# Mixer A's attention in a two-layer encoder trunk: values and evictions at later points, two banks for scores, one for both heads' outputs

### What is the reference?

```python
D_MODEL, SEQ, DEPTH, CHUNK, HEAD_DIM = 2048, 512, 2, 64, 64   # 16 heads of mixer A, 16 of mixer B
def hybrid_layer(x, norm_g, w_in, rel_bias, sinks, w_out, cos, sin):
    h = rmsnorm(x, norm_g)
    proj = jnp.einsum('bsd,de->bse', h, w_in)          # one projection for both mixers
    aq, ak, av, ag, bq, bk, bv, bg = jnp.split(proj, SPLITS, axis=-1)
    ya = chunk_relbias_attention(aq, ak, av, rel_bias) * silu(ag)
    yb = swa_sink_gqa(rope(bq), rope(bk), bv, sinks) * silu(bg)
    y = jnp.einsum('bse,ed->bsd', jnp.concatenate([ya, yb], axis=-1), w_out)
    return x + y                                        # after the last layer a final rmsnorm
```

### Which lines change?

Values of the two heads are computed at points 8 and 14 in place of 7 and 13, ScalarE copies half of a head's output at the same points behind its other work, and VectorE adds the halves at points 12 and 15. Both heads' outputs lie in one bank, `ps_o[0]`; the last key tile is two matmuls of 128 columns, accumulated like the others, in place of one of 256 columns into the other bank, so that the four small additions that joined them fall away. `ps_o[1]` becomes the second bank of mixer A's scores. ScalarE normalises a row of probabilities at the start of the next point, VectorE does the low part of the next weights ahead of the low part of the probabilities, and the eviction of a unit's second pair (`take_pair` with pair 1) moves from the unit's end into the first point of the next unit. The key's split moves by one point.

```diff
--- before.py
+++ after.py
...
 TURN_A = tuple(p + 2 for p in SCORES_A)
-PV_A = (7, 13)
+PV_A = (8, 14)
+HALF_OUT_AT = (8, 14)
+SUM_HALVES_AT = (12, 15)
 TANH_AT, TURN_V_AT, GATE_AT = 3, 4, 5
-HI_Q_AT, LO_Q_AT, HI_K_AT, LO_K_AT = 10, 11, 11, 12
+HI_Q_AT, LO_Q_AT, HI_K_AT, LO_K_AT = 10, 11, 12, 13
...
         q_b = arena[:, 0:Q_B].rearrange("p (r n h c) -> p r n h c", r=2, n=SEQ // CHUNK, h=2)
...
         o_half = sem("o_half")
         o_sum = sem("o_sum")
...
         in_w1, in_w2 = t_sw, t_cos
+
+        def score_bank(e):
+            return ps_o[1] if e % 2 else ps_s[0]
...
                     pe.wait_ge(k_done, v + 1)
-                if e >= 1:
-                    pe.wait_ge(biased, e0 + e)
+                if e >= 2:
+                    pe.wait_ge(biased, e0 + (e - 1))
                 n = (i + 1) * P
-                dst = ps_s[0][:, 0:n]
+                dst = score_bank(e)[:, 0:n]
                 qs = q_st[:, h, i * P:(i + 1) * P]
...
-                    both = ps_s[0][:, 0:2 * P].rearrange("p (w c) -> p w c", w=2)
+                    both = score_bank(e)[:, 0:2 * P].rearrange("p (w c) -> p w c", w=2)
                     pe.matmul(both, qs, k_st[:, :, h, 0:P], start=True, stop=True).then_inc(s_done, 1)
...
                 pe.wait_ge(pt_done, e0 + (h + 1) * QT)
-                for kt in range(QT - 1):
+                for kt in range(QT):
                     for part in (pt_hi, pt_lo):
-                        pe.matmul(ps_o[h][:, kt * P:SEQ], a_v[:, kt, h * P:(h + 1) * P],
-                                  part[:, kt * (PT_STEP + P):kt * PT_STEP + SEQ],
-                                  start=(kt == 0 and part is pt_hi), stop=(kt == QT - 2 and part is pt_lo))
-
-                pe.matmul(ps_o[1 - h][:, 0:2 * P].rearrange("p (w c) -> p w c", w=2), a_v[:, QT - 1, h * P:(h + 1) * P],
-                          pt_last, start=True, stop=True).then_inc(o_done, 1)
+                        mm = pe.matmul(ps_o[0][:, kt * P:SEQ], a_v[:, kt, h * P:(h + 1) * P],
+                                       part[:, kt * (PT_STEP + P):kt * PT_STEP + SEQ],
+                                       start=(kt == 0 and part is pt_hi), stop=(kt == QT - 1 and part is pt_lo))
+                mm.then_inc(o_done, 1)
...
                 for s in range(4):
-                    wait_bank(T, s)
+                    if s > 1:
+                        wait_bank(T, s)
                     for pt in range(PTS):
...
-            def softmax_a(e0, e, other):
-                n = (e % QT + 1) * P
-                row = probs[:, e % 2, 0:n]
+            def exp_a(e0, e):
+                row = probs[:, e % 2, 0:(e % QT + 1) * P]
                 act.wait_ge(biased, e0 + (e + 1))
...
                                      accum_out=psum_e[:, e % 2, 0:1]).then_inc(exp_done, 1)
-                other()
+
+            def normalise_a(e0, e):
+                row = probs[:, e % 2, 0:(e % QT + 1) * P]
                 act.wait_ge(rden_done, e0 + (e + 1))
...
                 act.wait_ge(o_done, g * 2 + (h + 1))
-                copy(t_ot[64 * h:64 * h + 64, :], ps_o[h][64 - 64 * h:128 - 64 * h, :]).then_inc(o_half, 1)
+                copy(t_ot[64 * h:64 * h + 64, :], ps_o[0][64 - 64 * h:128 - 64 * h, :]).then_inc(o_half, 1)
...
                 g, v, e0 = att
+                if p - 1 in SCORES_A:
+                    normalise_a(e0, SCORES_A.index(p - 1))
                 if p in TURN_A:
                     hi_p(g, e0, TURN_A.index(p))
-                if p in PV_A:
-                    half_out(g, PV_A.index(p))
                 if p in SCORES_A:
-                    softmax_a(e0, SCORES_A.index(p), other)
-                else:
-                    other()
+                    exp_a(e0, SCORES_A.index(p))
+                other()
+                if p in HALF_OUT_AT:
+                    half_out(g, HALF_OUT_AT.index(p))
...
                 if kind == "b":
-                    if p == HI_K_AT:
+                    if p == 11:
                         hi_k(lambda: act.wait_ge(rope_done, L * ROPES + 1))
...
                     low_part = probs[:, e % 2, P:2 * P]
-                    nc.vector.tensor_tensor(low_part, ps_s[0][:, P:2 * P], bias, ALU.add).then_inc(low_biased, 1)
+                    nc.vector.tensor_tensor(low_part, score_bank(e)[:, P:2 * P], bias, ALU.add).then_inc(low_biased, 1)
                     dve.wait_ge(low_biased, v2 + (e // QT + 1))
...
                 nc.vector.tensor_tensor_reduce(
-                    out=probs[:, e % 2, 0:n], in0=ps_s[0][:, 0:n], in1=bias,
+                    out=probs[:, e % 2, 0:n], in0=score_bank(e)[:, 0:n], in1=bias,
                     scale=-1.0, scalar=LOWEST, op0=ALU.add, op1=ALU.min,
...
-            def sum_halves(g, h, tile, k):
+            def sum_halves(g, h, tile):
...
                 dve.wait_ge(o_half, g * 2 + (h + 1))
-                rows, other = slice(64 * h, 64 * h + 64), slice(64 - 64 * h, 128 - 64 * h)
-                nc.vector.tensor_tensor(xy_rows(rows, tile), ps_o[h][rows, :], t_ot[rows, :], ALU.add).then_inc(o_join, 1)
-
-                y = xy_rows(rows, tile)[:, SEQ - P:SEQ]
-                parts = [ps_o[1 - h][half, w * P:(w + 1) * P] for half in (rows, other) for w in range(2)]
-                for n, part in enumerate(parts):
-                    dve.wait_ge(o_join, (k + h) * 4 + (n + 1))
-                    nc.vector.tensor_tensor(y, part, y, ALU.add).then_inc(o_join if n < 3 else o_sum, 1)
+                rows = slice(64 * h, 64 * h + 64)
+                nc.vector.tensor_tensor(xy_rows(rows, tile), ps_o[0][rows, :], t_ot[rows, :], ALU.add).then_inc(o_sum, 1)
...
                     bias_a(v, L * PAIRS + ab, e0, SCORES_A.index(p))
+                other()
                 if p in TURN_A:
                     lo_p(e0, TURN_A.index(p))
-                if p in PV_A:
-                    h = PV_A.index(p)
-                    sum_halves(g, h, tile, (L * PAIRS + ab) * 2)
+                if p in SCORES_A:
+                    invert(e0, SCORES_A.index(p))
+                if p in SUM_HALVES_AT:
+                    h = SUM_HALVES_AT.index(p)
+                    sum_halves(g, h, tile)
                     if h == 1:
                         gated(g, tile)
-                other()
-                if p in SCORES_A:
-                    invert(e0, SCORES_A.index(p))
...
                         take(T, 1, t_q)
-                    if p == LO_K_AT:
+                    if p == 12:
                         lo_k(L * V_LAYER + PAIRS)
...
-            def unit_sums(T, L, u, att, ab, g, v):
+            def unit_sums(T, L, u, att, ab, g, v, first=False, last=False):
...
                     def other():
-                        if isinstance(u, int) and p + LO_AHEAD >= 16:
+                        if last and p + LO_AHEAD >= 16:
                             lo_next(tile0(L) + A_SLOTS, p + LO_AHEAD - 16)
...
                             lo_in(T, p + LO_AHEAD)
-                    if p == PV_A[0]:
+                    if p == SUM_HALVES_AT[0]:
                         dve.wait_ge(y_kept, L * (16 * (PAIRS - 2)) + u * 16)
...
                     attend(att, p, L, ab, Y_STAGE, other)
+                    if p == 0 and not first:
+                        take_pair(T - 4, L, u - 1, 1, ((t_graw, 0.5), (t_v, 1.0)))
                     if p == TURN_V_AT:
...
                         lo_k(v)
-                take_pair(T, L, u, 1, ((t_graw, 0.5), (t_v, 1.0)))
...
                         attend(att, p, L, ab, ab, lambda: split_w(T, s + 1, pt))
+                        if p == 0:
+                            take_pair(T - 4, L, PAIRS - 1, 1, ((t_graw, 0.5), (t_v, 1.0)))
                         if p == TURN_V_AT:
...
                     carry_wait(dve)
-                with dve.Fori(1, PAIRS - 1) as u:
+                unit_sums(T + 4, L, 1, att_a(L, 0), 0, pair_a(L, 1), L * V_LAYER + 1, first=True)
+                with dve.Fori(2, PAIRS - 1) as u:
                     unit_sums(T + u * 4, L, u, att_a(L, u - 1), u - 1, pair_a(L, u), L * V_LAYER + u)
                 u = PAIRS - 1
-                unit_sums(T + u * 4, L, u, att_a(L, u - 1), u - 1, pair_a(L, u), L * V_LAYER + u)
+                unit_sums(T + u * 4, L, u, att_a(L, u - 1), u - 1, pair_a(L, u), L * V_LAYER + u, last=True)
                 unit(T + A_SLOTS, L, att_a(L, PAIRS - 1), PAIRS - 1, ("b", None, None))
```

More of the change, by code:

```diff
@@ L191, in trunk @@
         pt_lo = arena[:, 2 * SEQ + PT_A:2 * SEQ + 2 * PT_A]
-        pt_last = arena[:, 2 * SEQ:2 * SEQ + 2 * PT_A].rearrange("p (w c) -> p w c", w=2)[:, :, PT_A - P:PT_A]
         q_b = arena[:, 0:Q_B].rearrange("p (r n h c) -> p r n h c", r=2, n=SEQ // CHUNK, h=2)
@@ L279, in trunk @@
         o_half = sem("o_half")
-        o_join = sem("o_join")
         o_sum = sem("o_sum")
```

### What did one profiled run look like?

One profiled execution on the slowest core, in us unless ns is written; L12 is line 12 of the kernel. 1 busy time (PEld: TensorE's weight loads), 2 busy tenths in 40 slices (PEclk: granted clock), 3 DMA queues, 4 the chain that ended last, 5 costly groups with the idle time before them and its releaser, 6 DMA issues.

```text
span 1678.6 us, 28680 instructions
## 1 busy us (share of the span) xinstructions
PE 1613.9 (96%) x9257; PEld 1404.2 (84%) x9257; DVE 1279.6 (76%) x2747; ACT 935.3 (56%) x1969; POOL 386.4 (23%) x554
## 2 busy tenths in 40 slices
PE   8999999999999999999999999999999999999997
PEld 7888888888778888899987888888887888888997
DVE  7777777877677787888877777777776777788875
ACT  7656555565456665533465556655564566664333
POOL 1632332334022210000054332332321221000000
PEclk9999999999999999999999999999999999999999
DMA  6232333223422322344432322333324223233343
GB/s 229 79 94 76 98 97 101 87 81 95 158 91 90 103 97 91 109 157 153 158 112 72 104 90 80 96 94 99 94 80 162 88 93 115 76 113 107 129 142 113
DMA packets 77509, 180.67 MB, mean 108 GB/s; under 512 B 9408, under 2 KB 13792, under 8 KB 70640
## 3 DMA queue, kind: packets, MB, share of 16 engines
q1 hardware_dynamic: 76960, 178.99, 32.4%
q10 hardware_dynamic: 432, 0.55, 0.1%
q0 software_dynamic: 32, 0.08, 0.0%
HBM read 163.25 MB, written 11.62 MB: 104 GB/s over the span
## 4 chain that ended last, share of the span: by engine, by line
PE 48%; issue 29%; POOL 15%; DVE 4%; ACT 2%; POOLq 1%; DMA 0%; DVEq 0%; SPq 0%; ACTq 0%
PE ps_proj L711 9%; PE ps_proj L712 9%; PE ps_proj L713 9%; POOL w_raw L2251 4%; POOL w_raw L2253 3%; POOL w_raw L2256 3%; POOL w_raw L2254 3%; DVE w_lo L1553 1%; PE ps_o L993 1%; PE ps_o L997 1%; PE ps_o L998 1%; PE ps_o L823 1%; PE ps_s L798 1%; PE ps_s L982 1%; PE ps_s L981 1%
## 5 line engine op out<-in xcount | busy, mean ns | idle before, releaser
L1092 ACT ACTIVATE w_hi<-w_raw 128x512 fp32r<-128x512 f32 (+1 forms) x528 | 377.9, 726 | 234.2 <-DVE w_raw L1925 56.0
L1553 DVE TENSOR_TENSOR w_lo<-w_raw,w_hi 128x512 fp32r<-128x512 f32 (+1 forms) x528 | 442.3, 848 | 48.8 <-ACT w_hi L1092 45.4
L711 PE MATMUL ps_proj<-act_hi,w_hi 128*128 128x512 f32 x704 | 277.9, 395 | 0.0
L713 PE MATMUL ps_proj<-act_hi,w_lo 128*128 128x512 f32 x704 | 275.9, 392 | 0.0
L712 PE MATMUL ps_proj<-act_lo,w_hi 128*128 128x512 f32 x704 | 275.9, 392 | 0.0
L1553 DVE TENSOR_TENSOR arena<-ps_t,arena 128x512 fp32r<-128x512 f32 (+4 forms) x168 | 85.0, 509 | 130.1 <-ACT arena L1092 129.5
L2251 POOL TENSOR_TENSOR w_raw<-w_raw 128x128 f32<-128x128 f32 x112 | 65.0, 580 | 457.3 <-DMA w_raw<-w 457.3
L713 PEld LDWEIGHTS ps_proj<-act_hi,w_lo 128*128 128x128 f32 x704 | 132.8, 189 | 28.8
L711 PEld LDWEIGHTS ps_proj<-act_hi,w_hi 128*128 128x128 f32 x704 | 133.0, 189 | 25.0
L1158 ACT ACTIVATE probs<-probs,nmax 128x128 f32<-128x128 f32 (+3 forms) x128 | 72.0, 562 | 146.5 <-DVE nmax L1625 146.3
L712 PEld LDWEIGHTS ps_proj<-act_lo,w_hi 128*128 128x128 f32 x704 | 133.1, 189 | 24.4
(11 more groups left out here) (374 smaller groups left out, 4555.8 us busy)
## 6 DMA issues: line engine op xcount, KB each, us to landing
w_raw<-w SPq DMA_DIRECT2D x322, 256.0 KB, 3.0
w_raw<-w SPq DMA_DIRECT2D x51, 1024.0 KB, 4.9
temp<-temp SPq DMA_DIRECT2D x72, 64.0 KB, 4.2
strips_tables<-ext SPq DMA_DIRECT2D x16, 256.0 KB, 3.9
temp<-xT SPq DMA_DIRECT2D x16, 256.0 KB, 4.3
xs<-xy SPq DMA_DIRECT2D x16, 256.0 KB, 4.2
temp<-xs SPq DMA_DIRECT2D x16, 256.0 KB, 4.1
strips_tables<-ext SPq DMA_DIRECT2D x16, 224.0 KB, 4.1
```

The source lines that it names most:

```text
L711: pe.matmul(dst, wh, act_hi[:, k, :], start=start, stop=False)
L713: return pe.matmul(dst, wl, act_hi[:, k, :], start=False, stop=stop)
L1092: return nc.scalar.activation(dst, src, ACT.Copy, scale=scale)
L1553: return nc.vector.tensor_tensor(dst, src, hi, ALU.subtract)
```

### How fast was the old version?

| what | value |
|---|---|
| median of three runs | 1678.8 us |
| the profiled execution, its time and its span | 1680.35 us, 1678.6 us |
| TensorE matmuls busy | 1613.9 us (96%) |
| VectorE busy | 1279.6 us (76%) |
| ScalarE busy | 935.3 us (56%) |
| GpSimd busy | 386.4 us (23%) |
| granted TensorE clock, mean | 0.994 |

### What was predicted before the run?

TensorE, 96% busy, was taken to bound the kernel. The sum -17.3 - 10.8 + 12 + 5, with about 1 us less of small waits, gave -12 us: 1667 us, range 1650 to 1682.

### Did it help?

Run time went down by 1.7%.

The changed kernel takes 1648.87 us (1647.95 to 1649.05, four runs) against 1678.13 us: a ratio of 0.9825, 95% interval 0.9808 to 0.9842.

What follows compares the result with a forecast made beforehand.

Steps and rivals of the forecast that it cites:

- four small additions per head: VectorE loses 128 additions, 37.0 us; claimed to be off the path, their loss only making VectorE's bursts shorter.
- small waits for low weights: TensorE's small waits for low weights, claimed to shrink by about 1 us.
- 17.3 us won at the second score row: Mixer A: TensorE's 15 waits for the first row's bias, 17.3 us, claimed to go with two banks and moved eviction.
- 12 given back at the transposes of the fourth point: TensorE comes about 1 us earlier, waits for the same chain: 12 us back, roughly 0.85 in each of 14 units.
- GpSimd's sums of weight blocks: Fourth point: ScalarE waited 2.17 us for these sums before normalising and copying probabilities; claimed to be left alone.
- VectorE's new order: Low weights ahead of low probabilities; claimed not to relieve the transposes' 13.4 us wait, at worst to lengthen it.
- worst case: 128-column matmuls cost 10 us, transposes' wait grows by over 20 us, kernel takes 1684 us; slower overall given 0.18.
- The values one point later: Head values' 16 waits for VectorE's low probabilities, 10.8 us, claimed to go because that part is ready by then.
- The split of the last key tile: 32 more matmul steps on TensorE of 0.14 us each, estimated at +5 us, at twice that +10.
- three waits of TensorE: Mixer A: second score row 17.3 us, head values 10.8 us, both claimed to go; transposes 13.4 us, claimed to stay.

### Why was the prediction right in its direction and wrong in its size and its main cause?

**The main cause: four small additions per head on VectorE.** The prediction took them for off the path, worth about 1 us of small waits for low weights, since TensorE, busy for 96% of the span, bounds the kernel. This step failed. In the kernel before, with nothing changed but these 128 additions of 289 ns left out (and with them the last key tile's share of each output), the time fell from 1679.85 to 1652.78 us: 27.1 us, beside the 29.3 that the whole change won. They sat in a burst. In one unit, the stretch of 16 points (one chunk of weights each) in which the attention of one pair of heads is done, VectorE split the key, added, gated, joined projection results and split weights from 374.0 to 383.2 us with hardly a gap, and TensorE waited for it at five places of a unit: the second score row, the transposes of two points, the eighth score row, and the low weights of the last chunk. Without the additions each of these became 0.3 to 0.6 us shorter, 2.0 us in a unit of 53.8. Over the whole span the wait of the second score row fell from 17.3 to 11.8 us and that of the transposes from 13.4 to 5.8 us. The additions also stand ahead of the gating of the heads' output, which is stored before the next load is issued; how much of the 27.1 us came that way and how much by VectorE's lateness itself was not parted. Put back into the changed kernel, as additions that nothing uses, they brought it to 1700.01 us, part of that through a lower clock. VectorE's mean load of 76% said nothing about this; the rows of its timeline between the second head's sum and the next unit did. The 27.1 us were measured in the old kernel, and the parts of the change need not add up.

**The second score bank and the moved eviction: the wait went, the time did not.** The prediction counted 17.3 us won at the second score row and 12 given back at the transposes of the fourth point. The wait went to zero, and the transposes' wait grew by 17.4 us (from 13.4 to 30.8), 7.8 us of it in the last units of the two layers (8.0 there, 0.2 before). With one bank and the eviction at its old place the changed kernel took 1651.53 us against 1648.87, some 3 us: the second score row waited 14.2 us again, the transposes 13.9 in place of 30.8, and a unit was as long as with the two parts in place (51.49 and 51.53 us). So the mechanism was right and the term was mis-sized: nearly all was given back. The Trainium skill, "Perfetto Trace Analysis", section "Optimizing Tensor Performance", advises rotating independent matmul groups through PSUM banks, so that evacuating one overlaps the next group's matmuls. The trace agrees as to the wait at the bank, 17.3 us to none; the time it left almost alone: a later chain, that of the next paragraph, ended at the same moment.

**What held the fourth point.** The prediction named two things that make the transposes there wait, GpSimd's sums of weight blocks and VectorE's new order (low weights ahead of low probabilities), and both were seen. The chain begins earlier than it said: the next chunk's load stood in the DMA queue's program behind the store of the gated output. In one unit of the changed kernel the gate ran to 317.0 us, the load was issued at 318.35, GpSimd began at 321.73 and TensorE's transposes went at 327.27. With that load issued ahead of the store the kernel took 1631.87 us and the transposes' wait fell from 28.3 to 10.6 us. With VectorE's low probabilities ahead of the low weights it took 1642.09 us and the wait was 19.2 us: the new order costs about 7 us in time and 9 in that wait, so this piece of the change works against the rest, as the prediction feared in its worst case, only for less than the 20 us there.

**The values one point later: right.** The prediction had the wait of 10.8 us before the values go, and it is gone. With the values, ScalarE's copies and the first head's sum one point earlier again the changed kernel took 1659.12 us, 10 us more. In that run the wait's row shows 5.1 us, and the 14 units were 5.4 us longer; where the rest lies was not followed up.

**The split of the last key tile: mis-sized, on the dear side.** The prediction put 5 us on 32 more matmuls, a step of 0.14 us each, read from transposes of 128 columns. But two narrow matmuls stand in for a wider one, and in a full stream the steps between starts count, not the lengths of the records (248 and 281 ns). In the changed kernel the step from a head's first matmul of 128 columns to its second has a median of 62 ns, and from the second to the next work it is 110 to 113; in the kernel before the one of 256 columns took about 119. That is some 54 ns more in a head, an estimate of 1.7 us in 32 heads.

**The range** was too narrow at its lower end, 1650 us, since the sum was made of three waits of TensorE and 1 us of small ones, and left out what a lighter VectorE does to them and at the eighth score row. Its upper end, 1682 us, lay below the 1684 us of the worst case that the prediction itself named.

### What carries over to other kernels?

A mean load of 76% doesn't put an engine off the path: look at its timeline in the stretch where it runs without a gap and see which engine waits first behind it; there, small instructions in a chain can cost most of their length, here 27 of 37 us. Before a wait of the bottleneck engine is counted as won, follow the next wait in the same loop back to its start, here a store that a load stood behind, and see whether it ends earlier too. A change of several parts is worth one run for each part: here one part alone won 27 us, one 10, one next to nothing, and one cost 7.

### What was not expected of the hardware?

A stall of TensorE costs more than its idle time in the matmul rows. In the kernel before the matmul ahead of the second score row started at 386.00 us and that row at 387.35, a step of 1.35 us where 0.23 is usual, so 1.12 us were lost; the row shows 0.95 idle, as the record of the last matmul before a stall runs on for longer than the usual step and counts as busy:

```profile
386.00 0.39 PE L889 MATMUL ps_proj<-act_hi,w_lo 128*128 128x512 f32 x1
```

This is how busy time could fall by 13.3 us with 32 matmuls more. In the unit from 329.55 us of the kernel before, the steps beyond the median of their shape that no idle time shows add up to 2.1 us, in that from 265.77 of the changed kernel to 1.1: an estimate of 14 us in 14 units.

With the additions put back, TensorE stood for 3.5 us in one unit, and then its granted clock was 0.50 from 290 to 292 us and back at 1.00 from 294 us: the lower of the two levels, 1.2 GHz of 2.4 (the 0.90 and 0.75 beside it are means of stretches in which it changed). In the changed kernel, whose usual stall in a unit is 1.36 us, the granted clock was 1.00 in each of five stretches of 55 us from 110 to 385 us; in the first layer's last unit, where TensorE stood for 2.8 us up to 432.08 us, it was 0.50 from 432 to 434 us. The Trainium skill, "TensorE: Matmul & The Clock Gate", section "What's actually happening", has it that the clock knows just these two levels; the 0.50 and 1.00 of the rows agree.
